# Input layernorm interleaved with its projection, RG-LRU chains stepped across four channel tiles, and GELU composed from Square and Sigmoid

## The edit

The layernorm becomes a generator with three parts (cast and square; statistics and scaling; gain and bias). In the input stage `xt` and `hb` exist twice, and the three parts of the next tile's layernorm are issued between the three weight slots of the present tile's projection. In the RG-LRU `rr`, `ig`, `aa` and `mu` exist four times, the dependences of `xc`, `xcb`, `hs` and `y32` are followed by channel tile, and the four chains are issued round-robin, one step each; the cast and the square of the whole chunk become four each. Both GELUs become five operations, three of them on VectorE, through one scratch tile. `Hprev` is allocated after the RG-LRU scope.

```diff
-    def layernorm(r, gname, bname, N, scr_xb, scr_sq, tm, ...):
+    def layernorm_g(r, gname, bname, N, scr_xb, scr_sq, tm, ...):
         fw.cp("dve", scr_xb, r)
         fw.act(scr_sq, r, AF.Square)
+        yield
...
         fw.tt("dve", r, r, t.un(1).bc([128, 8, N]), ALU.mult)
+        yield
...
+    def gelu_tanh(dst, ps, tmp):
+        fw.act(tmp, ps, AF.Square)
+        fw.ts("dve", tmp, tmp, GC1 * 0.044715, ALU.mult, GC1, ALU.add)
+        fw.tt("dve", tmp, tmp, ps, ALU.mult)
+        fw.act(tmp, tmp, AF.Sigmoid)
+        fw.tt("dve", dst, tmp, ps, ALU.mult)
...
-                                    fw.act(GG[:, m - 8, i * NT:(i + 1) * NT], ps, AF.Gelu)
+                                    gelu_tanh(GG[:, m - 8, i * NT:(i + 1) * NT], ps, gtm.v())
...
+                        for _ in lnA(0):
+                            pass
+                        for i in range(4):
+                            gl = linA(i)
+                            gn = lnA(i + 1) if i < 3 else iter(())
+                            for _ in range(3):
+                                next(gn, None)
+                                next(gl, None)
...
+                        def chain(i, t):
+                            rr, ig, aa, mu = rrs[t], igs[t], aas[t], mus[t]
...
+                            for k in range(3):
+                                fw.stt("dve", xcv, xin[:, 1 + k:1 + k + NT],
+                                       vecs[:, cw + 4 * t + k:cw + 4 * t + k + 1], xcv, ALU.mult, ALU.add)
+                                yield
+                            fw.cp("dve", xcbv, xcv)
+                            yield
...
+                            fw.act(rr.v(), psr.v(), AF.Sigmoid, bias=vc("b_a", t))
+                            fw.act(ig.v(), psi.v(), AF.Sigmoid, bias=vc("b_x", t))
+                            yield
+                            fw.act(aa.v(), rr.v(), AF.Exp, scale=cneg[:, t:t + 1])
+                            fw.tt("dve", ig.v(), ig.v(), xcv, ALU.mult)
+                            yield
+                            fw.tt("dve", mu.v(), aa.v(), aa.v(), ALU.mult)
+                            yield
+                            fw.ts("dve", mu.v(), mu.v(), -1.0, ALU.mult, 1.0, ALU.add)
+                            yield
+                            fw.act(mu.v(), mu.v(), AF.Sqrt)
+                            yield
+                            fw.tt("dve", ig.v(), ig.v(), mu.v(), ALU.mult)
+                            yield
...
+                            fw.scan(hcv, aa.v(), ig.v(), init)
+                            yield
+                            fw.tt("dve", V(y32s[t], y32.t[:, t, :]), hcv, GG[:, t, i * NT:(i + 1) * NT], ALU.mult)
+                            yield
...
                         for i in range(4):
...
+                            gens = [chain(i, t) for t in range(4)]
...
+                                for g in gens:
+                                    if next(g, "done") != "done":
+                                        alive = True
+                            rms_lru(i)
...
-                            fw.act(Ynat[:, 2 * b:2 * b + 2, :], bk[b].v().re("p (t c) -> p t c", t=2), AF.Gelu)
+                            gelu_tanh(Ynat[:, 2 * b:2 * b + 2, :], bk[b].v().re("p (t c) -> p t c", t=2),
+                                      gtm2.v().re("p (t c) -> p t c", t=2))
```

More of the change, by code:

```diff
@@ L419, in vc, with layernorm_g @@
         return vecs[:, c:c + 1]
-    def layernorm(r, gname, bname, N, scr_xb, scr_sq, tm, out_bf=None, keep_f32=True, dst_f32=None):
+    def layernorm_g(r, gname, bname, N, scr_xb, scr_sq, tm, out_bf=None, keep_f32=True, dst_f32=None):
         if dst_f32 is None:
@@ L446, in layernorm @@
             fw.cp("dve", out_bf, dst_f32)
+        yield
+    def layernorm(*a, **kw):
+        for _ in layernorm_g(*a, **kw):
+            pass
+    GC1 = 2.0 * math.sqrt(2.0 / math.pi)
+    def gelu_tanh(dst, ps, tmp):
[4 more added lines that the diff above has]
+        fw.tt("dve", dst, tmp, ps, ALU.mult)
     def rmsnorm_finish(y32, gname, out_bf, sq4, rs):
@@ L691, in emit @@
                 Uj = [fw.sub(U, f"U{j}") for j in range(4)]
-                Hprev = fw.sbuf("Hprev", [128, 16, 2, 256], BF16)
                 with fw.scope():
@@ L697, in emit, with lnA, linA, epiA @@
                     with fw.scope():
-                        xt = fw.sbuf("xt", [128, 8, NT], F32, d_x)
+                        xts = [fw.sbuf("xt0", [128, 8, NT], F32, d_x), fw.sbuf("xt1", [128, 8, NT], F32, d_x2)]
+                        hbs = [fw.sbuf("hb0", [128, 8, NT], BF16), fw.sbuf("hb1", [128, 8, NT], BF16)]
                         scr1 = fw.sbuf("scr1", [128, 8, NT], BF16)
                         scr2 = fw.sbuf("scr2", [128, 8, NT], BF16)
-                        hb = fw.sbuf("hb", [128, 8, NT], BF16)
                         tmA = fw.sbuf("tmA", [128, NT], F32)
                         tmB = fw.sbuf("tmB", [128, NT], F32)
-                        for i in range(4):
+                        gtm = fw.sbuf("gtm", [128, NT], F32)
+                        def lnA(i):
                             tok0 = s * SEQ + i * NT
[L706 to L710, removed]
+                            fw.dma("sp", xts[i % 2].v(), xT_v[:, :, tok0:tok0 + NT])
+                            yield from layernorm_g(xts[i % 2].v(), "ln_in_g", "ln_in_b", NT, scr1.v(), scr2.v(),
+                                                   [tmA.v(), tmB.v()], out_bf=hbs[i % 2].v(), keep_f32=False)
+                        def linA(i):
+                            hb = hbs[i % 2]
+                            def epiA(m, ps):
                                 if m < 4:
@@ L716, in epiA @@
                                 else:
-                                    fw.act(GG[:, m - 8, i * NT:(i + 1) * NT], ps, AF.Gelu)
-                            linear(wb_in, 3, 4, 8, lambda kt: hb[:, kt, :], epiA)
+                                    gelu_tanh(GG[:, m - 8, i * NT:(i + 1) * NT], ps, gtm.v())
+                            yield from linear_g(wb_in, 3, 4, 8, lambda kt: hb[:, kt, :], epiA)
+                        for _ in lnA(0):
+                            pass
+                        for i in range(4):
[4 more added lines that the diff above has]
+                                next(gl, None)
+                            for _ in gn:
+                                pass
+                            for _ in gl:
+                                pass
                     with fw.scope():
@@ L726, in emit @@
                         rs = fw.sbuf("rs", [128, NT], F32)
[L727 to L730, removed]
-                        cw = VC["conv_w"]
-                        for i in range(4):
[L733 to L758, removed]
@@ new lines, in emit @@
+                        rrs = [fw.sbuf(f"rr{t}", [128, NT], F32) for t in range(4)]
+                        igs = [fw.sbuf(f"ig{t}", [128, NT], F32) for t in range(4)]
+                        aas = [fw.sbuf(f"aa{t}", [128, NT], F32) for t in range(4)]
+                        mus = [fw.sbuf(f"mu{t}", [128, NT], F32) for t in range(4)]
+                        xcs = [fw.sub(xc, f"xc{t}") for t in range(4)]
+                        xcbs = [fw.sub(xcb, f"xcb{t}") for t in range(4)]
+                        y32s = [fw.sub(y32, f"y32_{t}") for t in range(4)]
@@ new lines, in emit @@
+                        hss = [[fw.sub(hs[k], f"hs{k}_{t}") for t in range(4)] for k in range(2)]
+                        cw = VC["conv_w"]
+                        def chain(i, t):
+                            rr, ig, aa, mu = rrs[t], igs[t], aas[t], mus[t]
+                            xcv = V(xcs[t], xc.t[:, t, :])
+                            xcbv = V(xcbs[t], xcb.t[:, t, :])
+                            xin = XLp[:, t, i * NT:i * NT + NT + 4]
+                            fw.act(xcv, xin[:, 4:4 + NT], AF.Identity, bias=vc("conv_b", t),
+                                   scale=vecs[:, cw + 4 * t + 3:cw + 4 * t + 4])
+                            yield
[5 more added lines that the diff above has]
+                            yield
+                            psr = fw.bank()
+                            fw.mm(psr.v(), wab[:, 0, t, :], xcbv, True, True)
+                            psi = fw.bank()
+                            fw.mm(psi.v(), wab[:, 1, t, :], xcbv, True, True)
+                            fw.act(rr.v(), psr.v(), AF.Sigmoid, bias=vc("b_a", t))
[12 more added lines that the diff above has]
+                            yield
+                            hcv = V(hss[i % 2][t], hs[i % 2].t[:, t, :])
+                            init = 0.0 if i == 0 else V(hss[(i + 1) % 2][t], hs[(i + 1) % 2].t[:, t, NT - 1:NT])
+                            fw.scan(hcv, aa.v(), ig.v(), init)
+                            yield
+                            fw.tt("dve", V(y32s[t], y32.t[:, t, :]), hcv, GG[:, t, i * NT:(i + 1) * NT], ALU.mult)
+                            yield
@@ new lines, in rms_lru @@
```

(24 more changed lines are left out.)

## The program it belongs to

```python
h = layer_norm(x, ln_in_g, ln_in_b)                    # over 1024 features
z = h @ w_in                                           # 1024 -> 512 + 512 + 512
# S5 heads: diagonal complex scan of z[:, :512], then
y = jax.nn.gelu(y_scan + d * u)                        # tanh form (the default)
y_s5 = y * jax.nn.sigmoid(y @ w_glu + b_glu)
# RG-LRU heads, on z[:, 512:1024], gate z[:, 1024:]
xc = causal_depthwise_conv(x_lru, conv_w, conv_b)      # 4 taps
r  = sigmoid(xc @ w_a + b_a); ig = sigmoid(xc @ w_x + b_x)   # block diagonal
a  = exp(-8 * r * softplus(-lam))
h_t = a_t * h_{t-1} + sqrt(1 - a_t^2) * (ig_t * xc_t)
y_lru = h * jax.nn.gelu(gate)
y = concat(rms_norm(y_s5), rms_norm(y_lru))
# mix projection + LN, cross attention to 256 memory tokens + LN, squared-ReLU MLP + LN
```

## Baseline

| | |
|---|---|
| time, median of 4 runs | 3808.22 us (3807.26 to 3822.38) |
| profiled execution: its own time | 3806.51 us |
| profiled execution: span of the slowest core | 3804.8 us (cores 3788.5 to 3804.8) |
| TensorE matmul busy | 2047.2 us, 54% |
| VectorE busy | 1511.5 us, 40% |
| ScalarE busy | 1305.7 us, 34% |
| ScalarE table loads, part of its busy time | 140, 179.6 us |
| chain that ended last | PE 33%, DVE 31%, ACT 21%, issue 7%, DMA 6% |
| RG-LRU of the first sequence, most of it (window 450 to 722 us) | DVE busy 125.51, ACT 143.65, PE 41.06 of 272 us |
| S5 output and what follows it (window 870 to 1060 us) | PE busy 77.59, DVE 56.69, ACT 97.83 of 190 us |

### One profiled run, no edit

One profiled execution on the slowest core, in us unless ns is written; L12 is line 12 of the kernel. 1 busy time (PEld: TensorE's weight loads), 2 busy tenths in 40 slices (PEclk: granted clock), 3 DMA queues, 4 the chain that ended last, 5 costly groups with the idle time before them and its releaser, 6 DMA issues.

```text
span 3804.8 us, 29730 instructions; the slowest of 8 cores (3788.5 to 3804.8 us)
## 1 busy us (share of the span) xinstructions
PE 2047.2 (54%) x9552; PEld 900.2 (24%) x9552; DVE 1511.5 (40%) x1758; ACT 1305.7 (34%) x1631; POOL 115.0 (3%) x210
## 2 busy tenths in 40 slices
PE   3045500225348948758792540043346975848976
PEld 2012200112123423323341210031122332323432
DVE  6612255481435244342422235554234434244241
ACT  4024455306333233233312445512533323333231
POOL 0000000000000000000000000000000000000000
PEclk8567755557678979989896775556678998978988
DMA  1265300100324746647573520011043654654663
GB/s 40 90 119 105 83 0 0 67 13 26 78 45 87 132 97 112 104 100 122 112 140 87 108 51 0 0 67 39 8 92 56 111 100 108 119 117 89 122 132 67
DMA packets 60793, 299.10 MB, mean 79 GB/s; under 512 B 4576, under 2 KB 5856, under 8 KB 32864
## 3 DMA queue, kind: packets, MB, share of 16 engines
q0 software_dynamic: 31328, 215.23, 32.1%
q1 hardware_dynamic: 29312, 81.97, 6.2%
HBM read 486.19 MB, written 26.22 MB: 135 GB/s over the span
## 4 chain that ended last, share of the span: by engine, by line
PE 33%; DVE 31%; ACT 21%; issue 7%; DMA 6%; DVEq 1%; ACTq 0%; SPq 0%; POOLq 0%
PE bank L205 33%; ACT fa L295 4%; DVE fb L274 4%; DVE fa L274 4%; ACT L295 2%; DVE xc L285 2%; DVE xt L274 2%; ACT U L295 2%; DMA fa<-xT 2%; DVE ba L300 2%; ACT hb L295 1%; ACT rl L295 1%; ACT fb L295 1%; DVE ffb L274 1%; DVE fb L285 1%
## 5 line engine op out<-in xcount | busy, mean ns | idle before, releaser
L205 PE MATMUL bank<-h2b,ring 128*128 128x512 bf16 x2048 | 468.8, 391 | 80.2 <-DVE h2b L300 41.8
L205 PE MATMUL bank<-ffb,ring 128*128 128x512 bf16 x2048 | 454.4, 382 | 11.9 <-DVE ffb L274 11.9
L295 ACT ACT_TABLE_LOAD x140 | 179.6, 1283 | 503.2 <-PE bank L205 354.3
L274 DVE TENSOR_TENSOR ffb<-rl 128x512 bf16<-128x512 f32 x256 | 177.3, 693 | 318.2 <-ACT rl L295 318.2
L205 PEld LDWEIGHTS bank<-h2b,ring 128*128 128x128 bf16 x2048 | 204.3, 100 | 340.8 <-issue 113.5
L205 PEld LDWEIGHTS bank<-ffb,ring 128*128 128x128 bf16 x2048 | 201.6, 98 | 257.8 <-issue 19.7
L205 PE MATMUL bank<-hb,ring 128*128 128x512 bf16 x768 | 179.6, 398 | 143.7 <-ACT hb L295 143.7
L205 PE MATMUL bank<-ba,ring 128*128 128x512 bf16 x1024 | 232.0, 387 | 44.8 <-DVE ba L300 39.9
L295 ACT ACTIVATE rl<-bank 128x512 f32<-128x512 f32 x256 | 152.4, 595 | 244.1 <-DVE ffb L274 216.1
L205 PE MATMUL bank<-sq,ones_rms 128*128 128x512 bf16 x64 | 29.8, 620 | 352.1 <-ACT sq L295 352.1
L205 PE MATMUL bank<-ba,ones_ln 128*128 128x512 bf16 x192 | 72.7, 547 | 255.4 <-DVE ba L300 255.4
(11 more groups left out here) (165 smaller groups left out, 2845.1 us busy)
## 6 DMA issues: line engine op xcount, KB each, us to landing
ring<-wb_ff POOLq DMA_DIRECT2D x128, 1024.0 KB, 8.7
ring<-wb_in POOLq DMA_DIRECT2D x24, 1024.0 KB, 9.1
xt<-xT SPq DMA_DIRECT2D x8, 2048.0 KB, 10.7
ring<-wb_mix POOLq DMA_DIRECT2D x16, 1024.0 KB, 8.4
ring<-wb_q POOLq DMA_DIRECT2D x16, 1024.0 KB, 8.7
fa<-xT SPq DMA_DIRECT2D x8, 2048.0 KB, 11.2
ring<-wb_o POOLq DMA_DIRECT2D x16, 1024.0 KB, 9.1
outT<-fa SPq DMA_DIRECT2D x8, 2048.0 KB, 6.9
```

The source lines that it names most:

```text
L205: ins = self.nc.tensor.matmul(out.ap, lhsT.ap, rhs.ap, start=start, stop=stop, **kw)
L274: lambda E: E.tensor_tensor(out=out.ap, in0=a.ap, in1=b.ap, op=op))
L295: lambda E: E.activation(out=out.ap, in_=in_.ap, func=func, **kw))
```

## On the chip

Faster: a run takes 3.1% less time than it did.

| | before | after |
|---|---|---|
| time, median | 3808.8 us | 3697.6 us |
| ratio, 95% interval | | 0.9693 (0.9675 to 0.971) |
| span of the profiled execution | 3804.8 us | 3686.4 us |
| ScalarE table loads | 140 | 60 |

The kernel became 3.1% faster, which is 117 us of 3808 by the ratio. In some executions one die ran at a lower granted clock (0.70 to 0.74 against 0.76 to 0.79 in the kernel after) and took some per cent longer; ratios leave these out, medians count them, and where an experiment has no ratio the other executions are named.

The account below looks back on a forecast made before the run. The prediction took the three touched stages to be bound by latency between ScalarE and VectorE, with TensorE waiting. Its terms, 3808 - 140 - 30 + 60, gave near 3695 us counting table loads saved, range 3630 to 3755.

Parts of the forecast that it names:

- All three stages wait on latency between ScalarE and VectorE: Input stage, RG-LRU and S5 output: bound by latency between ScalarE and VectorE, TensorE waiting, so savings come off the end.
- RG-LRU: 46 us a chunk instead of 63, 140 us: RG-LRU: four tiles stepped together share table loads; 17 to 18 us saved a chunk, eight times, 140 us.
- VectorE's own work: RG-LRU chunk, stepped: convolution steps, casts, products, scaling and scans on VectorE, together some 31 us.
- the waits for ScalarE: RG-LRU chunk, stepped: about 6 us of waiting for Sigmoid and Exp.
- the rmsnorm tail: RG-LRU chunk, stepped: the rmsnorm at its end adds 8 to 9 us.
- the spacing of dependent steps: RG-LRU on VectorE: 12 convolution steps at 0.82 us, and four products a tile at 0.8.
- Input stage: 43 to 46 us a tile against 48.5 and a shorter last tile, 30 us in all: Input stage: layernorm could hide, ScalarE gains four serial GELUs; 15 us saved a sequence, 30 in all.
- S5 output: 58 or 86 us for sixteen GELUs instead of 40, taken as 60 us lost in all: S5 output: composed GELUs give back 18 to 46 us a sequence, 60 in all.
- The five serial operations: Composed GELU: five operations in series, with hand-overs of 0.95 plus 0.69 us, cost about 3.6 us.
- two cases: S5 output: 3.6 us a GELU, 58 in all, or 5.4 and 86 if VectorE's strided write is as slow as ScalarE's.
- the prediction's own adverse case: Slow strided write, input tiles 5 us longer, chunk only 57: 3808 - 48 + 40 + 92, about 3890 us; slower given 0.03.
- the 3 us taken off for table loads: Whole kernel: the sum of terms was put near 3695 us, counting table loads saved.

## Afterwards

### Why the prediction was right, and which terms were not

The main cause of the outcome is the RG-LRU's stepping over the four channel tiles. Put into the kernel before by itself it brought the ratio to 0.9576 (95% interval 0.9533 to 0.9619), 162 us, more than the 117 us of the whole change. The interleaved layernorm adds to that, and the composed GELU takes more than that away again: with both GELUs as one activation the changed kernel took 3546.9 us, against 3697.6. By the ratios the three parts are 162 us gained, 104 gained (from 0.9576 to 0.9304, the latter with an interval of 0.9282 to 0.9326) and 148 lost (from 0.9304 to 0.9693, interval 0.9675 to 0.971). The times of the stages themselves, from one stage's opening load to the next, give 161, 93 and 144. Each part is priced on top of the one before it, and the widths of the intervals leave the 104 uncertain by nearly 20 us.

- *All three stages wait on latency between ScalarE and VectorE, so what is saved there comes off the end.* Right in what follows from it. The stages that were not touched kept their times within 6 us in all, and the changes of the three stages add up to the change of the span: 198 gained in front, 87 lost in the S5 output. For the S5 output the reason was not right: before the change ScalarE ran its sixteen GELUs there without a pause, 39.77 us, so its own writes set that time, and the composition first put a chain between two engines in their place.
- *RG-LRU: 46 us a chunk instead of 63, 140 us.* Right in kind, the size too small: a chunk went from 61.8 to 41.9 us, 161 us in all. The four tiles do share each load, and the rest is overlap, and both were needed: without any table switch in the chain the old order took 50.95 us a chunk and the stepped order 39.2. The term that was mis-sized is VectorE's own work, forecast at 31 us and measured at 26 in the kernel after; the waits for ScalarE, 6, came out as forecast, and the rmsnorm tail took 10 instead of 8 to 9. The prediction took the spacing of dependent steps, 0.82 us for a convolution step and 0.8 for a product. Steps of four independent chains stand closer: twelve convolution steps in 8.03 us and four products in 2.47, thus 0.67 and 0.62 each. The table loads of the kernel fell from 140 to 60, and with the stepping alone to 68. The Trainium skill, page "ScalarE: Activation LUTs", section "Table sets: the hidden batching unit", tells the reader to batch activations by table set, and the traces agree with those counts. The Trainium skill, page "ScalarE: Activation LUTs", section "What ACT_TABLE_LOAD costs", gives 1283 ns for a load and about 2.66 us for a switch with the drain. The load is 1283 ns here too, but the switches that were taken out did not cost 2.66 each: in the old order two fewer on a tile's path saved 2.69 us, in the stepped order two fewer a chunk saved 2.6, so 1.3 each, and these measurements decide.
- *Input stage: 43 to 46 us a tile against 48.5 and a shorter last tile, 30 us in all.* The sum is near, 37 us (198 less the 161 of the RG-LRU), but it is made up otherwise. That ScalarE's list, lengthened by serial GELUs, sets the pace was right: with the GELUs composed two of the three distances from tile to tile are 41.3 and 42.9 us, and with one activation for each GELU 31.2 and 31.6. But the first interleaved tile has no GELU ahead of it and follows after 30.9 us, and the last stretch is longer, not shorter: from the last subtraction of the mean to the first convolution step 55.8 us instead of 46.5, since eight composed GELUs of 3.6 us stand there, four of them the tile's before. Even with the single activation this stretch takes 47.3 us.
- *S5 output: 58 or 86 us for sixteen GELUs instead of 40, taken as 60 us lost in all.* The five serial operations were priced rightly: 3.53 us with a write to consecutive addresses, against 3.6 forecast. But the mean of two cases was taken where one of them came true: 5.26 us a GELU, 84 for sixteen, 87 us lost in all. VectorE's write to every eighth element is as slow as ScalarE's, 2.42 us against 2.49. Written to consecutive addresses the product took 0.69 us and the kernel 3637.3 us, 53 us less by the ratios. That is what the stride costs the composed GELU; the single activation paid it as well, so the loss against it is that of the four operations ahead of the last product.

That the predicted 3695 us and the measured 3697.6 are this close is luck: the front gained 28 us more than forecast, and the S5 output lost 27 more, nearly the 92 of the prediction's own adverse case. The sum of its terms was 3698; the 3 us taken off for table loads have no row behind them.

### What to carry to other kernels

Chains that are alike and independent, each crossing engines and activation tables, are worth stepping together: the tables are loaded once for all of them, and each engine meets work that does not wait for its last result. Before an activation is replaced by a composition, count its hand-overs and its buffers: five operations of 0.43 to 0.69 us through one scratch tile took 3.5 us here, one after the other. Whether a second scratch tile, or stepping the GELUs as well, would have hidden it was not run. When work is interleaved, look at the stretch after the last pass too, where what was put off piles up: here it grew by 9 us. When a change has several parts, price each by itself; here one part hid a loss larger than the gain of another.

### What the runs showed of the hardware that was not expected

- The stride of the write set the time on either engine: 128x512 results in bf16, each 16 bytes from the last, took 2.42 us on VectorE and 2.49 on ScalarE (39.77 us for sixteen), against 0.69 and 0.60 to consecutive addresses. For VectorE an edit of the write alone shows it; for ScalarE it is a comparison of two stages of the kernel before.
- Instructions of VectorE overlap where they are independent: twelve convolution steps of about 0.74 us each took 8.03 us, 0.67 apart, while three dependent ones of 0.75 took 2.46, 0.82 apart.
- A switch of activation tables on the path cost about 1.3 us, hardly more than the load's own 1.28.
